# Normed chunks handed over by three engines in pairs, norm sums and weight rounding moved back, and condition loads put behind later weights

### Which function is being tuned?

```python
def rms_norm(x):
    x32 = x.astype(jnp.float32)
    y = x32 * lax.rsqrt(jnp.mean(x32 * x32, axis=-1, keepdims=True) + EPS)
    return y.astype(x.dtype)

def swiglu(h, w1, w3, w2):
    return (jax.nn.silu(h @ w1) * (h @ w3)) @ w2

    for layer in range(DEPTH_2):
        mod = cond @ ada_w[layer] + ada_b[layer]
        sh1, sc1, g1, sh2, sc2, g2 = jnp.split(mod, 6, axis=-1)
        h = modulate(rms_norm(x), sh1, sc1)
...
        x = x + g1[:, None, :] * y
        h = modulate(rms_norm(x), sh2, sc2)
        x = x + g2[:, None, :] * swiglu(h, ffn_w1[layer], ffn_w3[layer], ffn_w2[layer])
```

### Which lines change?

- **Sums.** The eighth square is added by DVE as well, and PE sums `ssum` alone: four one-column matmuls less for each of `x`, `ff1`, `ff2_0`, `od` and `ff2_1`, eight less for `ev`. In unit n0 the sums stand ahead of chunk 4 and the broadcast ahead of chunk 6; in `ev` the two sums ahead of chunks 3 and 4, the broadcast ahead of 6.
- **Normed chunks of `ff1`, `ff2_0`, `od` and `ff2_1`** (`shared_steps`, `shared_highs`, `odd_lows`). DVE issues the products in pairs. Chunks 0, 2, 4, 6 and 7 go to PSUM banks 5 and 6, chunks 1, 3 and 5 to T. The low parts of 1, 3 and 5 are POOL's, which DVE counts; where there is a shift, ACT adds it into R first. DVE's copy into `ssum` comes last.
- **Weights of unit n0+2** are rounded behind the sixth chunk's high part, in `ev` too.
- **HGRN2 heads.** The sums are spread over the chunks, one head at a time, and DVE makes the next head's product ahead of a low part.
- **`ff2_0`'s condition loads.** None stands behind the weight loads of units 2 to 4; DVE makes each pair ahead of its two pieces; PE sums in units 6 and 9 instead of 4 and 8.

The core of it (left out: names, unrolled loops, calls, and code that is no longer called):

```diff
+        def norm_tile(j):
+
+            return T[j // 2 % 2][:] if j in ODD else ps[6 if j in (2, 6) else 5][:]
...
                     load_ada(1, 0, 0)
+                    load_ada(1, 0, 1)
                 for u in range(24):
                     if u == 2:
                         sp.wait_ge(wc_done, (2, 4)[layer])
                     load(n0 + u)
-                    if layer == 0 and u < 11:
-                        load_ada(1, 0, u + 1)
-                    if layer == 0 and u >= 12:
-                        load_ada(1, 1, u - 12)
-                loads(n0 + 24, n0 + 34)
+                    if layer == 0 and u in (0, 1):
+                        load_ada(1, 0, u + 2)
+                    if layer == 0 and 5 <= u < 13:
+                        load_ada(1, 0, u - 1)
+                    if layer == 0 and u >= 13:
+                        load_ada(1, 1, u - 13)
+                load(n0 + 24)
+                if layer == 0:
+                    load_ada(1, 1, 11)
+                loads(n0 + 25, n0 + 34)
...
+            def odd_lows(name, hi, lo, shifted=True):
+                q0 = Q0[name + "_norm"]
+                for j in ODD:
+                    pool.wait_ge(op_hi, q0 + j + 1)
+                    src = R[j // 2 % 2][:] if shifted else norm_tile(j)
+                    nc.gpsimd.tensor_tensor(lo[:, j, :], src, hi[:, j, :].bitcast(F32), ALU.subtract).then_inc(odd_lo, 1)
...
                 for j in range(KC):
                     norm_high(q0, j, shift, to)
-                    if j == 1 and unit is not None:
+                    if j == 5 and unit is not None:
+                        high(unit)
+
+            def shared_highs(name, unit, shift=None, to=hnH):
+                odd0 = len(ODD) * SHARED.index(name)
+                for j in range(KC):
+                    tq[0] += 1
+                    src, bias, ready = norm_tile(j), None if shift is None else shift(j), (op_t, tq[0])
+                    if j in ODD and shift is not None:
+                        act.wait_ge(*ready)
+                        if j >= 4:
+                            act.wait_ge(odd_lo, odd0 + (j - 4) // 2 + 1)
+                        chain(nc.scalar.activation(R[j // 2 % 2][:], src, ACT.Identity, bias=bias))
+                        src, bias, ready = R[j // 2 % 2][:], None, (op_t, tq[0])
+                    high_op(Q0[name + "_norm"] + j, to[:, j, :], src, ready, bias)
...
+                norm_add(name, KC - 1, twice)
...
+            def shared_steps(name, gain, to, shift=None):
+
+                q0 = Q0[name + "_norm"]
+                odd0 = len(ODD) * SHARED.index(name)
+                dve.wait_ge(bc_done, NORMS[name] + 1)
+                dve.wait_ge(op_lo, q0)
+
+                def even_low(j):
+                    low_op(q0 + j, to[1][:, j, :], norm_tile(j), to[0][:, j, :], None if shift is None else shift(j))
+
+                def odd_low_counted(j):
+                    dve.wait_ge(odd_lo, odd0 + j // 2 + 1)
+                    dve.wait_ge(op_lo, q0 + j)
+                    dve.sem_inc(op_lo, 1)
+
+                for j in range(0, KC, 2):
+                    for c in (j, j + 1):
+                        if c >= 4:
+                            dve.wait_ge(op_lo, q0 + (5 if c == 7 else c - 3))
+                        nc.vector.scalar_tensor_tensor(out=norm_tile(c), in0=xT[:, c, :], scalar=gain(c), in1=ps[4][:],
+                                                       op0=ALU.mult, op1=ALU.mult).then_inc(op_t, 1)
+                    if j:
+                        odd_low_counted(j - 1)
+                    even_low(j)
+                even_low(KC - 1)
+                chain(nc.vector.tensor_copy(ssum[:], ps[4][:]))
 
...
                 nc.vector.tensor_tensor(T[h % 2][:], ps[(5, 6, 7, 4)[h]][:], gg[:, h, :], ALU.mult).then_inc(op_t, 1)
-                low_op(Q0["mix"] + 4 + h, uL[:, 4 + h, :], T[h % 2][:], uH[:, 4 + h, :])
+                for x in (h - 1,) if 0 < h < HG_H - 1 else (h - 1, h) if h else ():
+                    low_op(Q0["mix"] + 4 + x, uL[:, 4 + x, :], T[x % 2][:], uH[:, 4 + x, :])
...
                 for i in range(2):
                     for p in range(4):
-                        if i == 0 and p == 0:
-                            pair(0, 0)
-                            cond(0, 0)
-                            cond(0, 1)
-                            continue
+                        if i == 0:
+                            pair(p, 0)
                         cond(i, 2 * p)
                         cond(i, 2 * p + 1)
-                        pair(p, i)
+                        if i:
+                            pair(p, i)
...
-            def norm_sum(name, twice=False):
-
-                n = 2 if twice else 1
-                pe.wait_ge(sq_added, ADD0[name] + 7 * n)
-                for x in range(TB * n):
-                    nc.tensor.matmul(ps[6][:, x:x + 1], (ssum, gsum)[x // TB][:, x % TB * P:(x % TB + 1) * P], ones[:, 0:1],
-                                     start=x == 0, stop=False)
-                for x in range(TB * n):
-                    if x % TB == 0:
-                        pe.wait_ge(sq_done, SQ0[name] + 7 * n + x // TB + 1)
-                    last = sq[(SQ0[name] + 7 * n + x // TB) % 2]
-                    ins = nc.tensor.matmul(ps[6][:, x:x + 1], last[:, x % TB * P:(x % TB + 1) * P], ones[:, 0:1],
-                                           start=False, stop=x == TB * n - 1)
-                ins.then_inc(sum_done, 1)
+            def norm_sum(name, g=0, n=1):
+
+                pe.wait_ge(sq_added, ADD0[name] + 7 * n + g + 1)
+                for x in range(TB * g, TB * (g + 1)):
+                    ins = nc.tensor.matmul(ps[6][:, x:x + 1], (ssum, gsum)[g][:, x % TB * P:(x % TB + 1) * P], ones[:, 0:1],
+                                           start=x == 0, stop=x == TB * n - 1)
+                if g == n - 1:
+                    ins.then_inc(sum_done, 1)
...
+            def head_sums(h):
                 pe.wait_ge(h_sq, h + 1)
                 for tb in range(TB):
                     ins = nc.tensor.matmul(ps[4][:, 4 * h + tb:4 * h + tb + 1], dd[0][:, h, tb * P:(tb + 1) * P], ones[:, 0:1],
                                            start=True, stop=True)
                 ins.then_inc(h_sum, 1)
+
+            head_sums(0)
+            output_chunks(0, (2,))
+            head_sums(1)
+            output_chunks(0, (3,))
+            head_sums(2)
             unit_ready(AT["out"][0] + 1)
-            output_chunks(1, range(0, KC // 2))
+            output_chunks(1, (0,))
+            head_sums(3)
+            output_chunks(1, (1, 2, 3))
...
             def norm_beside(name):
-                return lambda k: norm_sum(name) if k == 2 else norm_broadcast(name) if k == 4 else None
+                return lambda k: norm_sum(name) if k == 4 else norm_broadcast(name) if k == 6 else None
...
             def roots_beside(k):
-                if k == 1:
-                    norm_sum("ev", True)
-                if k == 3:
+                if k in (3, 4):
+                    norm_sum("ev", k - 3, 2)
+                if k == 6:
                     pe.wait_ge(e_inv, 1)
                     broadcast(msq, 5).then_inc(bc_done, 1)
-                if k == 6:
+                if k == 7:
...
                 for i in range(2):
                     for u in range(12):
                         inside = sums_inside(1, i, u, u == 8) if layer == 0 else {}
-                        if layer == 0 and i == 0 and u < 5:
-                            inside = {4: {"between": lambda: conditioning_sums(1, 0, 3)}}.get(u, {})
+                        if layer == 0 and i == 0:
+                            inside = {6: {"between": lambda: conditioning_sums(1, 0, 3)},
+                                      9: {"between": lambda: conditioning_sums(1, 0, 7)}}.get(u, {})
```

More of the change, by code:

```diff
@@ L164 @@
 }
+ODD = (1, 3, 5)
+SHARED = ("ff1", "ff2_0", "od", "ff2_1")
 NORMS = {n: i for i, n in enumerate(("mix", "x", "ff1", "ev", "ff2_0", "od", "ff2_1"))}
 SQ0 = {n: 8 * (i - 1) + (8 if i > NORMS["ev"] else 0) for n, i in NORMS.items() if i}
-ADD0 = {n: q // 8 * 7 for n, q in SQ0.items()}
+ADD0 = SQ0
 PR_RING = 4
@@ L657, in _ @@
             n0 = AT["ff1"][0]
-            with pool.Fori(0, 4) as i:
+            low(n0)
+            second_low("ff1", n0 + 1)
+            odd_lows("ff1", uH, uL, shifted=False)
+            lows(n0 + 2, n0 + 8)
+            with pool.Fori(1, 4) as i:
                 for u in range(8):
-                    if u == 1:
-                        second_low("ff1", n0 + u, i * 8 + (n0 + u))
-                    else:
-                        low(n0 + u, i * 8 + (n0 + u))
+                    low(n0 + u, i * 8 + (n0 + u))
             n = AT["ev_in"][0]
@@ L721, in gated_ffn @@
                 n0 = AT[f"ff2_{layer}"][0]
-                with pool.Fori(0, 2) as i:
-                    for u in range(12):
-                        if u == 1:
```

(34 more changed lines are left out.)

26 lines of the change are left out of this document (11 added, 15 removed).

### What does the profiler show before the change?

The page is one execution under the profiler, slowest core; times in us unless marked ns, Lnnn a source line. Parts: engine busy times, 40 slices in busy tenths (PEclk is TensorE's granted clock), DMA queues, the critical chain, the costliest instruction groups (busy, mean ns, idle before and its releaser), DMA issues.

```text
span 2090.5 us, 26023 instructions
## 1 busy us (share of the span) xinstructions
PE 2032.4 (97%) x10142; PEld 1688.6 (81%) x10142; DVE 1203.1 (58%) x1955; ACT 749.7 (36%) x1023; POOL 890.1 (43%) x488
## 2 busy tenths in 40 slices
PE   7999899999999999998998999999999899999998
PEld 6878787988888888876787888888888788888887
DVE  5454656546889895668577777616665763111112
ACT  5344434333513222546552222224353343222221
POOL 3322424754344444345343444443553334444442
PEclk9999999999999999999999999999999999999999
DMA  4322202516577862240259778423341023223321
GB/s 142 108 84 79 76 1 94 163 67 151 132 196 186 198 163 93 70 135 21 56 126 203 184 181 197 121 86 96 102 143 51 31 81 95 95 93 101 101 91 71
DMA packets 227631, 233.41 MB, mean 112 GB/s; under 512 B 6699, under 2 KB 222580, under 8 KB 227388
## 3 DMA queue, kind: packets, MB, share of 16 engines
q1 hardware_dynamic: 227008, 231.71, 39.5%
q10 hardware_dynamic: 508, 0.12, 0.0%
HBM read 229.56 MB, written 2.24 MB: 111 GB/s over the span
## 4 chain that ended last, share of the span: by engine, by line
PE 86%; DVE 6%; issue 3%; ACT 2%; DMA 2%; POOL 1%; ACTq 0%; SPq 0%; DVEq 0%; POOLq 0%
PE ps L2349 21%; PE ps L2351 20%; PE ps L2350 20%; PE ps L2400 7%; PE ps L2405 3%; PE ps L3189 1%; PE ps L3175 1%; POOL wL L625 1%; PE ps L2862 1%; DMA raw<-in_w_xkv_dram 1%; PE ps L2793 1%; DVE adacc L1884 1%; ACT wH L787 1%; DVE ssum L1411 1%; PE ps L2643 1%
## 5 line engine op out<-in xcount | busy, mean ns | idle before, releaser
L625 POOL TENSOR_TENSOR wL<-raw,wH 128x1024 fp32r<-128x1024 f32 (+2 forms) x322 | 773.8, 2425 | 1023.6 <-ACT wH L787 962.4
L787 ACT ACTIVATE wH<-raw 128x2048 fp32r<-128x2048 f32 (+2 forms) x161 | 302.5, 1879 | 459.7 <-PE ps L2351 318.6
L2349 PE MATMUL ps<-uH,wH 128*128 128x512 f32 x1088 | 427.5, 393 | 10.0 <-issue 6.1
L2351 PE MATMUL ps<-uH,wL 128*128 128x512 f32 x1088 | 425.2, 391 | 0.0
L2350 PE MATMUL ps<-uL,wH 128*128 128x512 f32 x1088 | 425.0, 391 | 0.0
L1884 DVE SCALAR_TENSOR_TENSOR adacc<-adaw,adab,adacc 128x256 f32<-128x256 f32 x372 | 294.3, 791 | 13.1
L2349 PE MATMUL ps<-hnH,wH 128*128 128x512 f32 x728 | 287.4, 395 | 0.0
L2351 PE MATMUL ps<-hnH,wL 128*128 128x512 f32 x728 | 283.7, 390 | 0.0
L2350 PE MATMUL ps<-hnL,wH 128*128 128x512 f32 x728 | 283.2, 389 | 0.0
L2349 PEld LDWEIGHTS ps<-uH,wH 128*128 128x128 f32 x1088 | 205.4, 189 | 55.7 <-issue 9.8
L2351 PEld LDWEIGHTS ps<-uH,wL 128*128 128x128 f32 x1088 | 205.1, 189 | 43.3
(11 more groups left out here) (461 smaller groups left out, 3054.0 us busy)
## 6 DMA issues: line engine op xcount, KB each, us to landing
raw<-in_ffn_w_dram SPq DMA_DIRECT2D x60, 1024.0 KB, 5.4
adaw<-in_ada_w_dram SPq DMA_DIRECT2D x192, 256.0 KB, 7.2
raw<-in_w_dram SPq DMA_DIRECT2D x32, 1024.0 KB, 5.7
raw<-in_w_in_dram SPq DMA_DIRECT2D x14, 1024.0 KB, 5.5
raw<-in_od_w_in_dram SPq DMA_DIRECT2D x12, 1024.0 KB, 5.3
raw<-in_w_xkv_dram SPq DMA_DIRECT2D x8, 1024.0 KB, 5.6
raw<-in_ffn_w_dram SPq DMA_DIRECT2D x8, 768.0 KB, 4.3
raw<-in_ev_w_in_dram SPq DMA_DIRECT2D x5, 1024.0 KB, 5.4
```

The costliest lines, as they stand in the source:

```text
L625: nc.gpsimd.tensor_tensor(wL[n % 2][:, k0:k1, 0:c], raw[n % 2][:, k0:k1, 0:c], wH[n % 2][:, k0:k1, 0:c].bitcast(F32), ALU.subtract).then_i ...
L787: nc.scalar.activation(wH[n % 2][:, 0:kc, 0:c], raw[n % 2][:, 0:kc, 0:c], ACT.Copy).then_inc(w_hi, 1)
L2349: nc.tensor.matmul(out_ap, wh, xh, start=first, stop=False)
L2351: return nc.tensor.matmul(out_ap, wl, xh, start=False, stop=last)
```

### What were the times without the change?

| | |
|---|---|
| median of 3 runs | 2092.22 us (2087.59 to 2093.34) |
| profiled execution | 2092.28 us |
| its span in the trace | 2090.5 us |
| mean granted TensorE clock | 0.987 of full speed |
| PE busy | 2032.4 us, 97% |
| DVE, POOL, ACT busy | 1203.1, 890.1, 749.7 us (58%, 43%, 36%) |
| chain that ended last | PE 86%, DVE 6%, issue 3%, ACT 2%, DMA 2%, POOL 1% |
| DMA | 233.41 MB, 112 GB/s |

### What was predicted before the run?

PE, working in 97% of the span, bounds the kernel, so only its waits, half clock and extra instructions can be saved; 3.5 + 0.9 + 3.8 + 5.6 + 3.2 + 2 x 0.6 + 6.6 = 24.8 off 2092.3 gives 2067.5, range 2061 to 2079.

### Faster or slower?

The edit saved 0.79% of the run time.

The changed kernel takes 2074.66 us (median of 4 runs, 2072.8 to 2075.4), the kernel before 2091.91 (4 runs, 2087.59 to 2093.34). The ratio is 0.9921, 95% interval 0.9906 to 0.9936, so the change is faster by 17 us, 0.6 to 0.9%. The forecast was 2067.5, its range 2061 to 2079: the sign and the range held, and a gain of 24.8 us came out as 17.

What follows compares the result with a forecast made beforehand.

Steps and rivals of the forecast that it cites:

- `ff1` and `od`: Norm stages, unit n0: ff1 falls from 16.40 to 12.6, gaining 3.8; od from 15.90 to 12.7, gaining 3.2.
- the first rival: Clock stays low in two to four norm or head stages, longer wait in unit 9; about 2075, chance 0.25.
- the low end, 2078: Clock unchanged at heads, ff1, ev and od, longer wait in unit 9, nothing from two last norms; gain 14.2.
- `ev`, 5.6 forecast: Norm of ev, unit n: 16 records less and shorter waits take 19.60 to about 14.0.
- the move of those weights: Weights of n0+2 behind the sixth chunk cost nothing; ACT's and POOL's work still ends inside unit n0+1.
- Unit 9, 2.0 forecast: ff2_0's unit 9: PE waits 2.0 for condition pieces 5 to 8, which end at 18.3 from unit 8's start.
- the range's end: Unit 9 at its worst: a wait of 3.4 and a lower clock for 1.6.
- The stall at n0+4, 8.6 forecast: ff2_0: weights of n0+4 no longer behind a condition piece; stall of 6.06 and 2.5 of half clock go.
- `x`, 0.9 forecast: Norm of x: eight one-column records less, 0.113 each, gain 0.9.
- Heads, `od`, both `ff2` norms: Gains of 3.5 at the HGRN2 heads, 3.2 at od's norm, 0.6 at each of the ff2_0 and ff2_1 norms.
- The slower rival: Four shared norm stages: POOL's odd low parts take 3.7 instead of 1.28, clock falls; 2103, chance 0.03.

Runs made afterwards that it cites:

- ev_psum: The changed kernel with ev's products of the normed chunks in two PSUM banks instead of the tiles T; 2068.53 us, ratio 0.9882.
- unshared: The changed kernel with the sharing alone undone in ff1, ff2_0, od and ff2_1: products to T, all low parts by DVE; 2099.98 us.
- sums_early: The changed kernel with sums ahead of chunk 2 and broadcast ahead of chunk 4 again in ff1, ff2_0, od and ff2_1; 2079.94 us.
- conditions_alone: The kernel before with only the condition loads' part: order of loads, pairs ahead of pieces, sums in units 6 and 9; 2085.38 us, ratio 0.9966.

### Why the prediction held, and which terms were wrong

**The sign and the range** held because most places behaved as worked out. `ff1` and `od` came to 12.6 and 12.7, as in the sum; the clock stayed up there, which was the forecast against the first rival. That rival's own time, 2075, was nearly met, but not by its mechanism: no norm stage kept a low clock, and only unit 9 did. That the time lies inside the range is owed in part to its width: the low end, 2078, was reckoned with a low clock in four stages, which didn't come, and the 5.1 that `ev` fell short had no place in it.

**`ev`, 5.6 forecast, 0.5 measured: the step that failed.** The prediction reckoned unit n alone, and that came out (14.40 for 14.0); it left n+1 out of the sum. It named the lock for the condition pieces and for POOL's odd low parts, and didn't ask it of `ev`'s low parts, the one norm whose products stayed in SBUF while the weights of n+2 were moved up to them. It also costed the move of those weights at nothing and named `wL` as what might be late; what was late was DVE, locked by POOL as it made it. The kernel with `ev` in PSUM shows the size: 4.3 us.

The Trainium skill (SBUF — State Buffer, section "SBUF: two separate sides") has the rule that of a VectorE instruction with two SBUF inputs and a GpSimd instruction that reads SBUF, the one that starts first holds the shared ports for its whole length and the other stands. The trace agrees: 2.79 with T as an input, 0.75 with PSUM in its place, POOL's instruction at the same time in both.

**Unit 9, 2.0 forecast, 4.7 measured.** The wait was 2.40; the end of the pieces was right within 0.5 us, but by luck. The prediction gave pair 3's low parts 2.66 each, the row of `ff1`'s network, and let the sixteen instructions start at 7.2; the pair's own took 1.48 for both, and the sixteen began 2.3 after the start of unit 8. It let them meet two halves of POOL's work; they met four, at 2.0 each on top of 8.4, and took 16.57 instead of 11.1. The two errors, 4.9 and 5.5, cancel. The half clock behind the wait was in the range's end, not in the sum. The traces of `ev_psum`, `unshared` and `sums_early` have the same wait of 2.40 with the clock at 1.00 and lose 3.1 here, so the wait alone costs that much, and the clock 1.6 where it falls.

**The stall at n0+4, 8.6 forecast, 9.9 measured.** The mechanism was the one of the queue on SP; `conditions_alone` has it by itself.

**`x`, 0.9 forecast, 1.7 measured.** The traces with this part lie between 1.0 and 1.9, the two without it at zero, so the gain is real. Of what it has more than eight records, 0.6 lies in two waits for `wL` (1.08 and 1.04 before, 0.80 and 0.71 now); why they are shorter wasn't tried. The 1.6 of the mLSTM stretch, where nothing was changed, can't be put down to an edit: the other kernels lie there between 0.2 lost and 3.2 gained, and `conditions_alone`, with the old code up to there in every norm, has 1.2. **Heads, `od`, both `ff2` norms**: within 0.3 of their terms.

**The slower rival** did not come: POOL's odd low parts take 1.30. The `unshared` kernel shows that its mechanism was real one engine further, at 25 us.

```profile
1073.30 1.30 POOL L654 TENSOR_TENSOR uL<-R,uH 128x512 fp32r<-128x512 f32 x1
```
